# Reading the transposed input from HBM in a streaming-encoder layer: tiles 2 to 7 without TensorE's transposes

## The chip, the cores and the metric

The kernel runs on all 8 NeuronCores of one Trainium2 chip. Each core computes one of the 8 sequences of the batch, so the cores share nothing but the memory. The metric is the device time of one execution on the slowest core, in microseconds (us).

## The reference

The layer takes x (8 sequences, 4096 tokens, 1024 channels) in float32. Cut to what matters:

```
shift, scale, gate = split(silu(c) @ w_ada + b_ada)
h = rmsnorm(x, g_norm) * (1 + scale) + shift          # rmsnorm: x * rsqrt(mean(x*x, channels) + 1e-6) * gain
pv, pg, q, k, v, gg, a_low, mg_pool, mg_gla = split(h @ w_in)
y_pool = (group products of windowed means of pv, minus pv) * pool_scale * silu(pg)
log_a  = log_sigmoid(a_low @ w_alpha_up + b_alpha) / 16
y_gla  = rmsnorm per head(chunked gated linear attention(q, k, v, log_a)) * silu(gg)
merged = sigmoid(mg_pool) * (y_pool @ w_pool_out) + sigmoid(mg_gla) * (y_gla @ w_gla_out)
y = rmsnorm(x + gate * (merged @ w_out), g_final)
```

## The kernel before

A core works through its sequence in 8 tiles of 512 tokens, numbered 0 to 7; a tile has 4 row blocks of 128 tokens. Weights are bf16 and come in blocks of 1 MB (1024 rows by 512 columns). The first two tiles run together, so that each block that is read from the caller's float32 weights serves both (`pair_steps`); on the way a bf16 copy of each block goes to HBM (`wscr`). Tiles 2 to 7 (`tile_steps`) read 20 blocks each from there, through six places in SBUF; a block is asked for when the block six turns ahead of it has been used.

One list of steps, written out by hand, orders the work. Each engine walks the whole list and does its own part of each step, and semaphores hold the parts together. So where a step stands in the list says behind what it queues on every engine. SP issues nearly all DMAs and walks the list too: what it waits for at one step holds back all its later transfers. POOL issues the float32 weight loads of the first tiles.

The columns steps (`pg`, `pv`, `q`, `k`, `gg`, `mgp`, `wpo`, `mgg`, `wgo`, lines 519 to 530) are eight matmuls with 512 moving columns each, into one bank of PSUM. The rows steps (`v`, `wo`, lines 532 to 542) are sixteen matmuls into two banks. Six of the eight banks go round in the order of the list (`psum_turns`); TensorE waits until a bank's last user has been evicted. In a tile, the list `fill` holds 32 columns steps, numbered f = 0 to 31 (8 `gg`, 4 `mgp`, 4 `wpo`, 4 `mgp`, 4 `wpo`, 8 `mgg`), with the attention of the four row blocks (`S1`, `S2`, `on`, `oTp`, `yg`) set between them. After it stand 8 `wgo`, then `al`, `wo` and the decays (`up`, `us`, `ux`) of the next tile.

The normalised input h is wanted by every projection with the channels on the partitions, as hT (8 pieces of 128 channels by 512 tokens, bf16). Before, each tile's hT is made like this:

- `XL`: SP loads a row block of x, tokens on the partitions, into one of two buffers (line 1072).
- `XA`: ScalarE squares it and sums over the channels (line 687), POOL makes 1/rms of the sum (lines 1004 and 1006), VectorE multiplies the row block by it and writes bf16, `hn` (line 808).
- `XP`: TensorE transposes `hn`, eight 128x128 pieces for each row block (line 569), into four banks.
- `XF`: VectorE evicts the channel pieces 0 to 3 (line 826) and ScalarE the pieces 4 to 7 (line 693), with scale and shift, into hT.

For the next tile, `XA` stands at f = 4, 10, 15 and 22, and `XP` and `XF` at f = 29; for tile 2, `XA` stands at f = 58 and 61 and behind the first and fifth `wgo` of tile 0, and `XP` and `XF` behind the fifth `wgo` of tile 1. The first reader of hT is `al`, and every columns step of the next tile follows.

Of the kernel before, what the change touches and what calls it, by code (L numbers as in the profile page):

```python
# [8 lines left out]
F32 = mybir.dt.float32  # L9
# [7 lines left out]
T = 512  # L17
# [105 lines left out]
def pair_steps():  # L123
# [21 lines left out]
    for f, st in enumerate(fill):  # L145
        if f % 7 == 0 and f < 56:
            n = f // 7
            out.append(("S2", n // 4, n % 4))
            if n < 7:
                out.append(("S1", (n + 1) // 4, (n + 1) % 4))  # L150
        out.append(st)
        if f == 1:
            out += [("kTp", 1, 0), ("kTp", 1, 1)]
        if f % 7 == 2 and f < 56:
            out.append(("on", f // 28, f // 7 % 4))
        if f == 8:
            out += [("oTp", 0, 0), ("yg", 0, 0)]
        if f % 7 == 5 and 7 < f < 56:
            out += [("oTp", f // 28, f // 7 % 4), ("yg", f // 28, f // 7 % 4)]
        if f == 24:  # L160
            out.append(("gdg", 0, 0))
        if f == 27:
            out.append(("gb", 0, 0))
        if f == 53:
            out.append(("wso", 0, 0))
        if f in (30, 34, 38, 42):
            out.append(("xr", 0, (f - 30) // 4))
        if f in (44, 46):
            out.append(("XL", 2, (f - 44) // 2))
        if f in (58, 61):  # L170
            s = (58, 61).index(f)
            out += [("XA", 2, s), ("XL", 2, s + 2)]
        if f == 60:
            out.append(("wsg", 0, 0))
        if f == 62:
            out += [("wso", 0, 1), ("wsg", 0, 1)]
    for j in range(8):
        out.append(("wgo", 0, j))
        if j in (0, 4):
            out.append(("XA", 2, 2 + j // 4))  # L180
    out += [("xr", 1, s) for s in range(NSUB)]
    for j in range(8):
        out.append(("wgo", 1, j))
        if j == 4:
            out += [("XP", 2, s) for s in range(NSUB)] + [("XF", 2, 0)]
    out += [("wo", 0, 0), ("wo", 0, 1), ("al", 2, 0), ("wo", 0, 2), ("up", 2, 0), ("wo", 0, 3), ("us", 2, 0)]
# [7 lines left out]
def tile_steps(ti, NT):  # L194
# [31 lines left out]
    for f, (name, j) in enumerate(fill):  # L226
# [20 lines left out]
    out += [("wgo", ti, j) for j in range(8)]  # L247
# [90 lines left out]
def build_nc(NT):  # L338
# [6 lines left out]

    din("x", [NTOK, D])
    din("cols", [128, 54])
    din("w_blk", [len(NAMES), 128, 4096])
# [4 lines left out]
    y_out = nc.dram_tensor("y", [NTOK, D], F32, kind="ExternalOutput").ap()  # L353
    scr = nc.dram_tensor("wscr", [len(USE), 128, 8 * 512], BF16, kind="Internal").ap()
    order = steps(NT)
    bank, before, number = psum_turns(order)
# [15 lines left out]
    with ExitStack() as es:  # L372
# [24 lines left out]
        decay = [A.new([128, 4, NSUB], F32) for _ in range(2)]  # L397
        xt = [A.new([128, D], F32) for _ in range(2)]
        junk = A.new([128, D], BF16)
        hT = [A.new([128, 8, T], BF16) for _ in range(2)]  # L400
# [33 lines left out]

        hn = [A.view(offG + 2048 * i, [128, D], BF16) for i in range(4)]
        gate_bc = A.view(offQ, [128, D], F32)
        tmpG = [A.view(offG + 8192 + 2048 * i, [128, T], F32) for i in range(2)]
# [17 lines left out]
        names = ["m_" + k for k in KIND] + ["e_" + k for k in KIND]  # L455
        names += ["d_cols", "d_wup", "d_wal", "d_wpg", "d_gfin", "d_x0", "d_x1"] + ["d_xs%d" % n for n in range(8)]
        names += ["d_xr%d" % s for s in range(4)] + ["d_y%d" % s for s in range(4)] + ["d_yp%d" % s for s in range(4)]
        names += ["d_in_" + key for key in home] + ["d_keep_" + key for key in home if key not in ("q0", "y0", "m0")] + ["d_w%d" % i for i in range(NSLOT)]
        names += ["k_zero", "k_ident", "k_tri", "k_fill", "k_const", "k_sc", "k_nb", "k_g1", "k_mod", "k_diag"]
        names += ["m_XP", "x_sq", "x_mean", "x_rs", "x_hn", "x_hT", "x_hTa", "g_ln", "g_scan", "g_geb", "g_dec", "g_done", "s_bf",  # L460
                  "o_sq", "o_mean", "o_rs", "o_yg", "p_old", "p_hist", "p_add", "p_comb", "p_fix", "p_out", "w_tmp", "w_sg", "w_so",
# [30 lines left out]
        def tile_in(w, ti):  # L492

            w.wait_ge(S["x_hT"], 4 * (ti + 1))
            w.wait_ge(S["x_hTa"], 4 * (ti + 1))

# [174 lines left out]
        def scalar(eng):  # L671
            w = Once(eng)
            junk_by = (S["x_sq"], 0)
            for step, ti, i in order:
# [13 lines left out]
                elif step == "XF":  # L688
# [94 lines left out]
        def vector(eng):  # L783
            w = Once(eng)
            adds = {"n": 0}
            for step, ti, i in order:
# [3 lines left out]
                if step == "setup":  # L790
# [180 lines left out]
        def gpsimd(eng):  # L971
            w = Once(eng)
            for step, ti, i in order:
# [26 lines left out]
                elif step == "XA":  # L1000
                    w.wait_ge(S["x_sq"], n + 1)
                    w.wait_ge(S["x_hn"], n - 1)
                    rs = stat[:, 2 + n % 2:3 + n % 2]
                    eng.tensor_scalar(out=rs, in0=stat[:, n % 2:n % 2 + 1], scalar1=1.0 / D, scalar2=EPS, op0=ALU.mult, op1=ALU.add).then_inc(S["x_mean"], 1)
# [38 lines left out]
        def sync(eng):  # L1043
# [15 lines left out]
            for step, ti, i in order:  # L1059
# [3 lines left out]
                elif step == "XL":  # L1063
                    r0 = ti * T + i * 128
                    if n >= 8:
                        w.wait_ge(S["x_hn"], n - 1)
# [4 lines left out]
                    dst, there, _ = x_of(n)  # L1071
                    eng.dma_start(out=dst, in_=dr["x"][r0:r0 + 128, :]).then_inc(there, 16)
                elif step == "XF" and ti == 1:
                    eng.dma_start(out=gfin_bc, in_=dr["g_final"].rearrange("(o n) -> o n", o=1).to_broadcast([128, D])).then_inc(S["d_gfin"], 16)
# [74 lines left out]
def make_in_maps(inputs, NT, cores):  # L1149
# [17 lines left out]
    for b in cores:  # L1167
        m = dict(shared)
        m["x"] = f(inputs["x"][b, :NT * T])
        m["cols"] = f(np.concatenate([as_cols(a) for a in (  # L1170
            inputs["c"][b], inputs["g_norm"][0], b_ada[D:2 * D], b_ada[:D], inputs["pool_scale"][0], inputs["b_alpha"][0],
# [12 lines left out]
```

## Time and profile before

| | |
|---|---|
| median of 3 runs | 1304.8 us (1304.59 to 1304.93) |
| the profiled execution | 1304.67 us, span 1303.1 us on core 1 |
| spans of the 8 cores | 1298.4 to 1303.1 us |
| TensorE busy | 1238.6 us (95%) |
| VectorE, ScalarE, POOL busy | 664.6 us (51%), 528.5 us (41%), 159.9 us (12%) |
| DMA | 226.77 MB, 174 GB/s |

The span runs from the first to the last instruction of the slowest core. Engines: PE is TensorE's matmuls, PEld its weight loads, DVE VectorE, ACT ScalarE, SP the queue that issues DMAs. Matmuls are pipelined, so the duration of one (about 380 ns) is longer than the distance from one to the next; TensorE's time is read from the starts. "Idle before, releaser" names what an engine waited for and for how long.

### The profile page before, as it was taken

What the parts mean: (1) busy time and instruction counts of PE and PEld (TensorE: products, weight loads), DVE (VectorE), ACT (ScalarE), POOL (GpSimd) and SP (SyncE); (2) the same over time, 40 slices, a digit from 0 to 9 for tenths busy, and PEclk for the clock granted to TensorE, in tenths of its full rate; (3) what the DMA queues carried; (4) which work ended last, traced back from release to release, by engine and by line L of the source; (5) the groups of instructions that cost most, each with busy time, mean ns of one, the idle gap of its engine ahead of it and who ended that gap; (6) DMA issues with size and microseconds to landing.
All of it is one profiled execution on the core that took longest, in us unless ns stands there. A gap on an engine that the chain in (4) does not pass through costs nothing.

```text
span 1303.1 us, 19432 instructions; the slowest of 8 cores (1298.4 to 1303.1 us)
## 1 busy us (share of the span) xinstructions
PE 1238.6 (95%) x6628; PEld 602.8 (46%) x6628; DVE 664.6 (51%) x893; ACT 528.5 (41%) x1011; POOL 159.9 (12%) x295
## 2 busy tenths in 40 slices
PE   2679899999999999999999999999999999999996
PEld 1244445554444554445544455445544455444542
DVE  1158733444859244573447543583544734465335
ACT  1354056334153452536434354335525364343531
POOL 2201001111013010021101110021100111012001
PEclk9989899999999999999999999999999999999998
DMA  9999715957555554455625464265634555344631
GB/s 175 204 219 211 195 34 145 216 124 185 216 200 174 202 219 149 171 166 194 222 101 188 159 254 175 103 220 195 226 134 171 175 201 206 118 145 164 226 114 65
DMA packets 38432, 226.77 MB, mean 174 GB/s; under 512 B 4528, under 2 KB 4544, under 8 KB 17088
## 3 DMA queue, kind: packets, MB, share of 16 engines
q1 hardware_dynamic: 34272, 197.70, 42.5%
q0 software_dynamic: 4064, 27.84, 13.4%
q8 instruction: 55, 0.90, 0.3%
q14 instruction: 41, 0.34, 0.1%
HBM read 215.61 MB, written 37.75 MB: 194 GB/s over the span
## 4 chain that ended last, share of the span: by engine, by line
PE 84%; DVE 7%; DMA 5%; issue 2%; ACT 1%; POOL 0%; DVEq 0%; POOLq 0%; SPq 0%; ACTq 0%
PE ps L529 61%; PE ps L541 15%; DMA arena<-w_blk 3%; DMA arena<-x 2%; DVE arena L914 2%; PE ps L650 1%; PE ps L636 1%; PE ps L643 1%; PE ps L637 1%; DVE arena L956 1%; PE ps L577 1%; PE ps L569 1%; DVE arena L963 1%; DVE arena L919 1%; PE ps L615 1%
## 5 line engine op out<-in xcount | busy, mean ns | idle before, releaser
L529 PE MATMUL ps<-arena 128*128 128x512 bf16 x4096 | 902.0, 380 | 10.2 <-DMA arena<-w_blk 6.4
L529 PEld LDWEIGHTS ps<-arena 128*128 128x128 bf16 x4096 | 399.4, 98 | 482.9 <-issue 18.9
L541 PE MATMUL ps<-arena 128*128 128x512 bf16 x1024 | 227.7, 379 | 4.8 <-DVE arena L963 4.1
L541 PEld LDWEIGHTS ps<-arena 128*128 128x128 bf16 x1024 | 98.5, 98 | 125.8 <-issue 11.6
L914 DVE TENSOR_TENSOR arena<-arena 128x1024 f32<-128x1024 f32 (+3 forms) x80 | 98.9, 1236 | 50.3 <-ACT arena L768 43.0
L808 DVE TENSOR_SCALAR arena<-arena 128x1024 bf16<-128x1024 f32 x32 | 24.1, 753 | 129.5 <-POOL arena L1006 129.5
L724 ACT CAST arena<-ps 128x1024 bf16<-128x1024 f32 x32 | 32.4, 1013 | 142.0 <-PE ps L541 142.0
L881 DVE SCALAR_TENSOR_TENSOR arena<-arena,ps 128x256 f32<-128x256 f32 x128 | 53.0, 476 | 53.9 <-PE ps L643 53.9
L941 DVE TENSOR_TENSOR arena<-ps,arena 128x512 bf16<-128x512 f32 x64 | 44.1, 690 | 66.5 <-PE ps L529 66.2
L963 DVE TENSOR_TENSOR arena<-ps,arena 128x1024 f32<-128x1024 f32 x32 | 39.0, 1219 | 70.8 <-PE ps L541 70.8
L968 DVE SCALAR_TENSOR_TENSOR arena<-arena 128x1024 f32<-128x1024 f32 x32 | 40.8, 1281 | 63.2 <-POOL arena L1040 63.2
L753 ACT ACTIVATE arena<-ps 128x256 bf16<-128x256 f32 x128 | 47.3, 384 | 57.7 <-PE ps L637 57.7
L780 ACT ACTIVATE arena<-ps 128x512 bf16<-128x512 f32 x64 | 38.1, 597 | 75.4 <-PE ps L529 75.2
L1033 POOL COPY arena<-arena 128x32 f32<-128x32 f32 x32 | 21.0, 657 | 372.3 <-ACT arena L768 372.3
L768 ACT COPY arena<-ps 128x512 f32<-128x512 f32 x64 | 36.4, 590 | 70.6 <-PE ps L529 44.1
L756 ACT ACTIVATE arena<-arena 128x256 bf16<-128x256 f32 x128 | 54.5, 496 | 21.7 <-DVE arena L881 21.7
L956 DVE TENSOR_TENSOR arena<-ps,arena 128x512 f32<-128x512 f32 x64 | 44.2, 690 | 34.7 <-PE ps L529 24.4
L777 ACT ACTIVATE arena<-ps 128x512 bf16<-128x512 f32 x64 | 37.3, 595 | 59.8 <-PE ps L529 59.3
L897 DVE TENSOR_TENSOR arena<-ps,arena 128x1024 bf16<-128x1024 bf16 x32 | 22.0, 688 | 69.6 <-PE ps L650 67.8
L774 ACT ACTIVATE arena<-ps 128x512 bf16<-128x512 f32 x64 | 37.6, 600 | 44.0 <-PE ps L529 43.0
L743 ACT ACTIVATE arena<-ps 128x512 bf16<-128x512 f32 x64 | 36.8, 591 | 36.1 <-PE ps L529 35.6
L935 DVE SCALAR_TENSOR_TENSOR arena<-arena 128x512 bf16<-128x512 f32 x64 | 45.6, 753 | 5.5 <-DVE arena L919 4.8
(93 smaller groups left out, 941.9 us busy)
## 6 DMA issues: line engine op xcount, KB each, us to landing
arena<-wscr SPq DMA_DIRECT2D x120, 1024.0 KB, 5.7
arena<-x SPq DMA_DIRECT2D x64, 512.0 KB, 6.8
arena<-w_blk POOLq DMA_DIRECT2D x26, 1024.0 KB, 15.8
wscr<-arena SPq DMA_DIRECT2D x20, 1024.0 KB, 12.5
y<-arena SPq DMA_DIRECT2D x32, 512.0 KB, 6.0
arena<-w_pool_group POOLq DMA_DIRECT2D x1, 512.0 KB, 28.1
arena<-g_final SPq DMA_DIRECT2D x1, 512.0 KB, 38.5
arena<-w_al POOLq DMA_DIRECT2D x1, 32.0 KB, 23.8
```

What stands on the lines that cost most here:

```text
L529: r = eng.matmul(pb, lhsT=sl[:, k, c0:c0 + 128], rhs=rhs[:, k, :], start=(k == 0), stop=(k == 7))
L541: r = eng.matmul(pp[:, cb * 512:(cb + 1) * 512], lhsT=lhs[:, k, s * 128:(s + 1) * 128], rhs=sl[cb][:, k, :], start=(k == 0), stop=(k == 7))
L753: eng.activation(out=junk[:, hs], in_=pO[:, hs], func=AF.Square, accum_out=stat[:, c:c + 1]).then_inc(S["o_sq"], 1)
L756: eng.activation(out=S_bf[:, h, :], in_=A_f[:, h, :], func=AF.Copy, scale=decay[ti % 2][:, h, i:i + 1]).then_inc(S["s_bf"], 1)
L780: eng.activation(out=ypool[o][:, i, :], in_=ps1("mgg", ti, i), func=AF.Sigmoid).then_inc(S["e_mgg"], 1)
L881: r = eng.scalar_tensor_tensor(out=A_f[:, h, :], in0=A_f[:, h, :], scalar=dec[:, h:h + 1], in1=pD[:, h * 256:(h + 1) * 256], op0=ALU.mult, ...
L914: eng.tensor_tensor(out=dst[:, :, lo:528], in0=src[:, :, lo:528], in1=src[:, :, lo - m:528 - m], op=ALU.add).then_inc(S["p_add"], 1)
L935: r = eng.scalar_tensor_tensor(out=ypool[o][:, c, :], in0=out[:, dc, 16:528], scalar=cols[:, 32 + c:33 + c], in1=ypool[o][:, c, :], op0=AL ...
L941: eng.tensor_tensor(out=mrg[o][:, i, :], in0=ps1("wpo", ti, i), in1=mrg[o][:, i, :], op=ALU.mult).then_inc(S["e_wpo"], 1)
L956: eng.tensor_tensor(out=tmpG[i % 2], in0=ps1("wgo", ti, i), in1=ypool[o][:, i, :], op=ALU.mult).then_inc(S["w_tmp"], 1)
L963: eng.tensor_tensor(out=yy, in0=ps1("wo", ti, i, 2), in1=yy, op=ALU.add).then_inc(S["e_wo"], 1)
L968: eng.scalar_tensor_tensor(out=yy, in0=yy, scalar=stat[:, 36 + i:37 + i], in1=gfin_bc, op0=ALU.mult, op1=ALU.mult).then_inc(S["f_out"], 1)
```

## The change

For tiles 2 to 7, the caller also hands x over as `xT`, channels on the partitions (for each tile, 128 partitions with eight pieces of 512 tokens). `XP` and `XF` are gone for these tiles, and so is the product `hn`. Instead:

- `XA` still makes 1/rms of each row block (ScalarE, POOL). `XW`: SP stores the 128 numbers to HBM (`rscr`). `XB`: SP loads the 512 numbers of the tile back, sent to all 128 partitions (`rs_b`).
- `XT`: SP loads the pieces of xT, four buffers for eight pieces; the second four wait until ScalarE has read the first.
- `XG`, in two halves of four pieces: VectorE multiplies a piece by `rs_b` in place (float32), ScalarE applies scale and shift and writes the bf16 piece of hT.

`XA` moves to f = 3, 6, 10 and 13, `XB` stands at f = 18, `XG` at f = 24 and 29, `XT` at f = 4 and behind the first half. The four buffers lie where `hn` lay. Tiles 0 and 1 keep the transposes.

```diff
@@ pair_steps, for tile 2
-        if f in (44, 46):
-            out.append(("XL", 2, (f - 44) // 2))
-        if f in (58, 61):
-            s = (58, 61).index(f)
-            out += [("XA", 2, s), ("XL", 2, s + 2)]
+        if f in (38, 40):
+            out.append(("XL", 2, (f - 38) // 2))
+        if f in (44, 47, 51, 54):
+            s = (44, 47, 51, 54).index(f)
+            out += [("XA", 2, s), ("XW", 2, s)]
+            if s < 2:
+                out.append(("XL", 2, s + 2))
+        if f == 50:
+            out += [("XT", 2, k) for k in range(4)]
...
-        if j in (0, 4):
-            out.append(("XA", 2, 2 + j // 4))
+        if j == 0:
+            out.append(("XB", 2, 0))
+        if j == 6:
+            out += [("XG", 2, 0)] + [("XT", 2, k) for k in range(4, 8)]
...
-            out += [("XP", 2, s) for s in range(NSUB)] + [("XF", 2, 0)]
+            out.append(("XG", 2, 1))
@@ tile_steps
-        if nxt and f in (4, 10, 15, 22):
-            s = (4, 10, 15, 22).index(f)
-            out.append(("XA", ti + 1, s))
+        if nxt and f in (3, 6, 10, 13):
+            s = (3, 6, 10, 13).index(f)
+            out += [("XA", ti + 1, s), ("XW", ti + 1, s)]
             if s + 2 < NSUB:
                 out.append(("XL", ti + 1, s + 2))
+        if nxt and f == 4:
+            out += [("XT", ti + 1, k) for k in range(4)]
+        if nxt and f == 18:
+            out.append(("XB", ti + 1, 0))
+        if nxt and f == 24:
+            out += [("XG", ti + 1, 0)] + [("XT", ti + 1, k) for k in range(4, 8)]
...
         if nxt and f == 29:
-            out += [("XP", ti + 1, s) for s in range(NSUB)] + [("XF", ti + 1, 0)]
+            out.append(("XG", ti + 1, 1))
@@ scalar
+                elif step == "XG":
+                    for k in range(4 * i, 4 * i + 4):
+                        w.wait_ge(S["x_mul"], 8 * (ti - 2) + k + 1)
+                        r = eng.activation(out=hTt[:, k, :], in_=xch[k % 4], func=AF.Identity, scale=g1_col[:, k:k + 1], bias=shift_col[:, k:k + 1])
+                        r.then_inc(S["x_hTa"], 1)
@@ vector
-                elif step == "XA":
+                elif step == "XA" and ti < 2:
...
+                elif step == "XG":
+                    w.wait_ge(S["d_rb"], 16 * (ti - 1))
+                    for k in range(4 * i, 4 * i + 4):
+                        w.wait_ge(S["d_xc%d" % (k % 4)], 16 * (2 * (ti - 2) + k // 4 + 1))
+                        eng.tensor_tensor(out=xch[k % 4], in0=xch[k % 4], in1=rs_b, op=ALU.mult).then_inc(S["x_mul"], 1)
@@ gpsimd, XA: 1/rms goes to rsx[:, ti % 2, i] for ti >= 2, once d_rw shows its last store done
@@ sync
+                    if n >= 10:
+                        w.wait_ge(S["x_sq"], n - 1)
+                elif step == "XW":
+                    w.wait_ge(S["x_rs"], n + 1)
+                    w.wait_ge(S["d_rb"], 16 * (ti - 3))
+                    eng.dma_start(out=rscr[ti % 2, i * 128:(i + 1) * 128].rearrange("(p o) -> p o", o=1), in_=rsx[:, ti % 2, i:i + 1]).then_inc(S["d_rw"], 16)
+                elif step == "XB":
+                    w.wait_ge(S["d_rw"], 64 * (ti - 1))
+                    w.wait_ge(S["x_mul"], 8 * (ti - 2))
+                    eng.dma_start(out=rs_b, in_=rscr[ti % 2:ti % 2 + 1, :].to_broadcast([128, T])).then_inc(S["d_rb"], 16)
+                elif step == "XT":
+                    if i < 4:
+                        w.wait_ge(S["e_q"], done("q", ti - 1, 3))
+                    else:
+                        w.wait_ge(S["x_hTa"], 8 * (ti - 1) + i - 3)
+                    eng.dma_start(out=xch[i % 4], in_=dr["xT"][ti, :, i * T:(i + 1) * T]).then_inc(S["d_xc%d" % (i % 4)], 16)
```

## Rows read from the trace of the kernel before

**Rows 1.** The page: busy time of each engine, share of the span, and the DMA total.
```profile
PE 1238.6 (95%) x6628; PEld 602.8 (46%) x6628; DVE 664.6 (51%) x893; ACT 528.5 (41%) x1011; POOL 159.9 (12%) x295
...
DMA packets 38432, 226.77 MB, mean 174 GB/s; under 512 B 4528, under 2 KB 4544, under 8 KB 17088
```

**Rows 2.** TensorE's waits from 400 to 1303 us: us in total, times, longest.
```profile
PE ps L541 <- DVE arena L963: 3.3, 5, 0.9
```

**Rows 3.** Busy us (instructions) by stretch, then granted clock, DMA share, GB/s.
```profile
520.00:650.00 130.00, 129.42 (x671) 62.73 (x671) 66.02 (x83) 61.15 (x119) 17.93 (x32) 1.00 0.54 187
```

**Rows 4.** TensorE's timeline in tile 3: start us, us, line, operation, count.
```profile
612.69 7.07 PE L529 MATMUL ps<-arena 128*128 128x512 bf16 x32
...
635.42 13.98 PE L529 MATMUL ps<-arena 128*128 128x512 bf16 x64
...
651.40 1.95 PE L569 MATMUL ps<-arena 128*128 128x128 bf16 x32
653.19 17.43 PE L529 MATMUL ps<-arena 128*128 128x512 bf16 x80
670.55 1.89 PE L577 MATMUL ps<-arena 128*16 128x512 bf16 x8
```

**Rows 5.** TensorE's timeline around the first, the second and the last transposes.
```profile
305.55 38.15 PE L529 MATMUL ps<-arena 128*128 128x512 bf16 x176
343.96 1.95 PE L569 MATMUL ps<-arena 128*128 128x128 bf16 x32 [0.25 <-DVE arena L958]
...
500.23 1.89 PE L529 MATMUL ps<-arena 128*128 128x512 bf16 x8
502.55 15.70 PE L529 MATMUL ps<-arena 128*128 128x512 bf16 x72 [0.43 <-DVE arena L826]
...
1108.87 1.95 PE L569 MATMUL ps<-arena 128*128 128x128 bf16 x32
1110.65 17.43 PE L529 MATMUL ps<-arena 128*128 128x512 bf16 x80
```

**Rows 6.** Lines by form: busy us, mean ns of one, idle before, releaser.
```profile
L956 DVE TENSOR_TENSOR arena<-ps,arena 128x512 f32<-128x512 f32 x64 | 44.2, 690 | 34.7 <-PE ps L529 24.4 <-DVE arena L958 10.3
...
L780 ACT ACTIVATE arena<-ps 128x512 bf16<-128x512 f32 x64 | 38.1, 597 | 75.4 <-PE ps L529 75.2
...
L736 ACT ACTIVATE arena<-arena 128x1024 bf16<-128x1024 f32 x32 | 33.9, 1060 | 26.3 <-DVE arena L963 25.7
...
L808 DVE TENSOR_SCALAR arena<-arena 128x1024 bf16<-128x1024 f32 x32 | 24.1, 753 | 129.5 <-POOL arena L1006 129.5
L693 ACT ACTIVATE arena<-ps,arena 128x512 bf16<-128x512 bf16 x32 | 22.3, 778 | 39.4 <-PE ps L569 25.5 <-DVE arena L816 13.9
```

**Rows 7.** VectorE's timeline in the pair stage and in tile 3.
```profile
327.02 0.68 DVE L956 TENSOR_TENSOR arena<-ps,arena 128x512 f32<-128x512 f32 x1
...
346.52 1.90 DVE L826 TENSOR_SCALAR arena<-ps,arena 128x512 bf16<-128x512 bf16 x4
...
642.80 1.22 DVE L890 TENSOR_TENSOR arena<-ps,arena 128x1024 bf16<-128x1024 f32 x1
```

**Rows 8.** DMA issues of the whole run: count, KB each, median us to landing.
```profile
arena<-wscr SPq DMA_DIRECT2D x120, 1024.0 KB, 5.7
...
arena<-g_final SPq DMA_DIRECT2D x1, 512.0 KB, 38.5
...
arena<-cols SPq DMA_DIRECT2D x1, 27.0 KB, 2.3
```

**Rows 9.** The same, of the stretch from 540 to 690 us.
```profile
arena<-x SPq DMA_DIRECT2D x8, 512.0 KB, 7.3
```

**Rows 10.** Line 1109, the weight blocks of tiles 2 to 7.
```profile
DMA to landing us min/median/max: 4.7/5.7/15.6
```

**Rows 11.** Columns as in rows 3, the stretch in which g_final was loaded.
```profile
50.00:95.00 45.00, 37.56 (x218) 20.26 (x217) 19.32 (x28) 22.09 (x34) 4.38 (x10) 0.92 1.02 222
```

More of the change, by code:

```diff
@@ L346, in build_nc @@
     din("x", [NTOK, D])
+    din("xT", [NT, 128, 8 * T])
     din("cols", [128, 54])
@@ L354, in build_nc @@
     scr = nc.dram_tensor("wscr", [len(USE), 128, 8 * 512], BF16, kind="Internal").ap()
+    rscr = nc.dram_tensor("rscr", [2, T], F32, kind="Internal").ap()
     order = steps(NT)
@@ L398, in build_nc @@
         xt = [A.new([128, D], F32) for _ in range(2)]
+        rsx = A.new([128, 2, NSUB], F32)
+        rs_b = A.new([128, T], F32)
         junk = A.new([128, D], BF16)
@@ L435, in build_nc @@
         hn = [A.view(offG + 2048 * i, [128, D], BF16) for i in range(4)]
+        xch = [A.view(offG + 2048 * i, [128, T], F32) for i in range(4)]
         gate_bc = A.view(offQ, [128, D], F32)
@@ L456, in build_nc @@
         names += ["d_cols", "d_wup", "d_wal", "d_wpg", "d_gfin", "d_x0", "d_x1"] + ["d_xs%d" % n for n in range(8)]
+        names += ["d_xc%d" % k for k in range(4)] + ["d_rw", "d_rb"]
         names += ["d_xr%d" % s for s in range(4)] + ["d_y%d" % s for s in range(4)] + ["d_yp%d" % s for s in range(4)]
@@ L459, in build_nc @@
         names += ["k_zero", "k_ident", "k_tri", "k_fill", "k_const", "k_sc", "k_nb", "k_g1", "k_mod", "k_diag"]
-        names += ["m_XP", "x_sq", "x_mean", "x_rs", "x_hn", "x_hT", "x_hTa", "g_ln", "g_scan", "g_geb", "g_dec", "g_done", "s_bf",
+        names += ["m_XP", "x_sq", "x_mean", "x_rs", "x_hn", "x_hT", "x_hTa", "x_mul", "g_ln", "g_scan", "g_geb", "g_dec", "g_done", "s_bf",
                   "o_sq", "o_mean", "o_rs", "o_yg", "p_old", "p_hist", "p_add", "p_comb", "p_fix", "p_out", "w_tmp", "w_sg", "w_so",
@@ L492, in tile_in @@
         def tile_in(w, ti):
-            w.wait_ge(S["x_hT"], 4 * (ti + 1))
-            w.wait_ge(S["x_hTa"], 4 * (ti + 1))
+            if ti < 2:
+                w.wait_ge(S["x_hT"], 4 * (ti + 1))
+                w.wait_ge(S["x_hTa"], 4 * (ti + 1))
+            else:
+                w.wait_ge(S["x_hTa"], 8 * ti)
         def tensor(eng):
@@ L1001, in gpsimd @@
                     w.wait_ge(S["x_sq"], n + 1)
-                    w.wait_ge(S["x_hn"], n - 1)
-                    rs = stat[:, 2 + n % 2:3 + n % 2]
+                    if ti < 2:
+                        w.wait_ge(S["x_hn"], n - 1)
+                        rs = stat[:, 2 + n % 2:3 + n % 2]
+                    else:
+                        w.wait_ge(S["d_rw"], 64 * (ti - 3))
+                        rs = rsx[:, ti % 2, i:i + 1]
                     eng.tensor_scalar(out=rs, in0=stat[:, n % 2:n % 2 + 1], scalar1=1.0 / D, scalar2=EPS, op0=ALU.mult, op1=ALU.add).then_inc(S["x_mean"], 1)
@@ L1064, in sync @@
                     r0 = ti * T + i * 128
-                    if n >= 8:
+                    if n >= 10:
+                        w.wait_ge(S["x_sq"], n - 1)
+                    elif n >= 8:
                         w.wait_ge(S["x_hn"], n - 1)
@@ L1072, in sync @@
                     eng.dma_start(out=dst, in_=dr["x"][r0:r0 + 128, :]).then_inc(there, 16)
+                elif step == "XW":
[9 more added lines that the diff above has]
+                        w.wait_ge(S["e_q"], done("q", ti - 1, 3))
+                    else:
+                        w.wait_ge(S["x_hTa"], 8 * (ti - 1) + i - 3)
+                    eng.dma_start(out=xch[i % 4], in_=dr["xT"][ti, :, i * T:(i + 1) * T]).then_inc(S["d_xc%d" % (i % 4)], 16)
                 elif step == "XF" and ti == 1:
@@ L1169, in make_in_maps @@
         m["x"] = f(inputs["x"][b, :NT * T])
+        m["xT"] = f(m["x"].reshape(NT, T, 8, 128).transpose(0, 3, 2, 1).reshape(NT, 128, 8 * T))
         m["cols"] = f(np.concatenate([as_cols(a) for a in (
```

## The prediction

> Tiles are numbered 0 to 7 as in the program; "step f" is the f-th entry of a tile's list `fill`.
>
> **What bounds the kernel now.** I read the page's totals first: TensorE is busy for 95% of the span, VectorE for 51%, ScalarE for 41% [rows 1]. Busy time of TensorE is modelled, so I asked for its waits: between 400 and 1303 us the longest are 3.3 us in all, in five places, for line 963, the eviction of a `wo` row block [rows 2]. The stage table says the same of a steady stretch: 129.42 of 130 us busy at a clock of 1.00, that is 2.4 GHz, with VectorE at 66 us, ScalarE at 61 and the DMA engines at 0.54 [rows 3]. The timeline of TensorE then gives prices by start times. From 176 and 80 matmuls in one row each, (38.15 - 17.43) / 96 = 0.2158 us is the spacing of one 512-column matmul [rows 4, 5], so a step of eight is 1.727 us. The reader is to see that from tile 2 on TensorE issues without a gap and every other engine has room: TensorE's instruction stream is the time.
>
> **What goes.** The 32 transposes that tile 3's list holds for tile 4 start at 651.40 and the next matmul at 653.19, so this block holds TensorE for 1.79 us [rows 4]. The last of the six blocks costs 1110.65 - 1108.87 = 1.78 [rows 5], and the four others are like these two. Six blocks: 10.7 us. Two waits belong to the blocks alone. Ahead of the first one, 176 matmuls from 305.55 end at 305.55 + 176 x 0.2158 = 343.53, and it starts at 343.96, late by 0.43, because its PSUM banks waited for VectorE's line 958 [rows 5]. After tile 2's block, eight matmuls from 500.23 end at 501.96 and the next one starts at 502.55, late by 0.59, on the eviction in line 826 [rows 5]. Without the blocks these bank turns fall away: counted through `psum_turns`, each `mgg` and `wgo` bank then comes back after six turns, where some came back after three or four. Together 1.0 us. The bank turn that costs most, the second `wo` block behind the first one (line 963), is the same in the new count, so I leave its 3.3 us where it is.
>
> On the other engines go, for each tile, four `hn` products (line 808, 0.753 each) and four evictions (line 826, 1.90 together at 346.52) on VectorE, and four of line 693 (0.778 mean) on ScalarE [rows 6, 7].
>
> **What comes, beside TensorE.** VectorE gets eight 128x512 f32 products for each tile. The nearest row is line 956, 0.690 [rows 6]; half of line 808 (0.38) and line 890's 1024 columns (1.22 [rows 7]) are far bounds. 8 x 0.690 = 5.5 replaces 3.0 + 1.9 = 4.9 us. ScalarE gets eight 128x512 activations from SBUF; the nearest is line 693, 0.778, the bounds are half and all of line 736's 1024 columns, 0.53 and 1.06 [rows 6]. 6.2 replaces 3.1. Both have over 60 us idle in 130 [rows 3]; the price is 0 if nothing queues behind them for long. What does queue: in XG's first half (after step 24), ScalarE's sigmoid that frees the bank of step 25 for step 30; in its second half (after step 29), the sigmoid of step 30, whose bank `wgo` 4 needs. VectorE has the `wgo` evictions behind it.
>
> I put the clock of the tile on it. Steps 21 to 28 run from 635.42, so step 24 ends at 642.33; step 29 ends at 651.40 [rows 4]. VectorE finishes the `on` product at 642.80 + 1.22 = 644.02 [rows 7] and may start XG there. Four products and the activation behind the last end at about 644.02 + 2.76 + 0.1 + 0.78 = 647.7, the sigmoid (line 780, 0.60 [rows 6]) 0.8 later with its signal; the bank is wanted at 651.40. So 1/rms may reach all rows 2.9 us after 644.02, at 646.9, before TensorE sees it. The second four pieces of xT are issued as ScalarE frees the buffers, about 645.7 to 647.9; step 30's sigmoid must be done six steps after 651.40, at 661.8, and needs 2.3 us after the last landing (product, activation, sigmoid): they may take 11.6 us. The projection `al`, which reads the whole new hT, comes 670.55 - 653.19 = 17.4 us after step 29 and is later than both.
>
> The DMAs: for each tile eight loads of xT (256 KB each), four stores of 128 single numbers and one load of 2 KB to each of 128 rows, some 2.3 MB; six tiles make 14 MB on 227, 6% more [rows 1]; the DMA share in the steady stretch would go from 0.54 to about 0.57. SP issues 13 more. Its own waits (for `x_rs`, the stores, the freed buffers) hold back weight blocks queued behind it, but a block is issued five blocks, 5 x 4 x 1.727 = 34.5 us, ahead of its use and lands in 5.7 us (15.6 at worst) [rows 8, 10]: 19 us of cover even then. POOL keeps its two instructions, sooner.
>
> No row of before shows the way of 1/rms through HBM. It starts when the last store can be issued: x of the fourth row block is asked for after step 6 and lands some 7.3 us later [rows 9], and its squares stand behind step 13 in ScalarE's list; I take 621.0, past step 13's end at 612.69 + 32 x 0.2158 = 619.6 [rows 4]. From there to 646.9 are 25.9 us, less 1.3 for two issues and signals: 24.6 us for both landings. Bounds for one landing: 2.3 us, the 27 KB of `cols` on an empty queue, and 15.6, the longest of a weight block [rows 8, 10]; g_final, the only vector of before that is sent to all partitions, took 38.5, but at a DMA share of 1.02 [rows 8, 11]. I take 7.3 for each, the median of the x loads of this stretch [rows 9], as their traffic is the same: 14.6 together, hidden with 10 us left, price 0. The ends are 4.6 (price 0) and 31.2 (price 6.6 us in each of six tiles).
>
> One rule speaks against this step. These small transfers are issued between blocks of 1 MB on one queue, and a block took 5.7 us to land [rows 8]. The Trainium skill, "DMA: Bandwidth & Descriptors", section "Queues, rings and completion order", says that each DMA engine consumes the descriptors of a ring in order, so a store of four bytes has to wait for the block ahead of it. By that each of the two landings would be the block's time and its own, an estimate of about 8 us; 16 for both stays under the cover, and the rule speaks for rival B below. No run here shows it yet.
>
> The pair stage (tiles 0 and 1) has VectorE nearer to the edge: there it starts the `wgo` evictions only at 327.02 and ends that of tile 1's step 4 at 346.52, three microseconds after its matmuls (343.53) [rows 5, 7]. Two `hn` products (1.5) go from this run of work, two halves of XG come: step 5 would be evicted at 346.52 - 1.5 + 2.76 + 2.76 + 2 x 0.69 = 351.9. Its bank is wanted by the second `wo` block at 343.53 + 3 x 1.727 + 16 x 0.2158 = 352.2: price 0, with no room; 3 us if xT lands late there.
>
> **Sum.** The profiled execution took 1304.67 us (span 1303.1 and 1.6 around it). 1304.67 - 10.7 - 1.0 = 1293.0; the median of the runs is 0.1 above it, so 1293.1.
>
> **Rivals.**
> - A: the pair stage pays. VectorE, late in `wgo` [rows 7], gets the products on top and TensorE waits some 3 us there, once. For: no room as counted. Against: the `hn` products that stood in its way are gone. Time 1296 to 1299.
> - B, slower: 1/rms comes late. The two landings through HBM last over 24.6 us, VectorE stops at XG's first half, ScalarE behind it, and TensorE waits for step 25's bank, in all six tiles. It decides from 24.6 + 1.95 = 26.6 us on, where the gain of 11.7 / 6 for each tile is gone; at 31.2 it is 1293.1 + 6 x 6.6 = 1332.7. For: the 38.5 of g_final [rows 8]. Against: a share of 0.54 in the steady stretch, not 1.02 [rows 3, 11].
> - C, no change: TensorE's time is not what is saved, since another engine sets the pace of a tile. VectorE's two products for a `wgo` step, 1.38 [rows 6], fit under 1.727, and rows 2 show no other wait; time 1304.8.
> - D: the wait on line 963 (3.3 in five places) goes as well, as TensorE meets VectorE at another moment: 1289.8.
>
> **How the numbers follow.** Forecast 1291.5 to 1296: 0.74. A 0.09, B 0.08, C 0.05, D 0.04. The measurement tells 0.2%, 2.6 us, from no change. Faster: 0.74 + 0.09 + 0.04 = 0.87; same 0.05; slower 0.08. The range 1291 to 1299.5 holds the forecast and A; B, C and D lie outside.
>
> **What would show it.** Right: line 569 has 64 transposes left instead of 256, the tile period falls from (1110.65 - 653.19) / 3 = 152.5 us by 1.8, TensorE has no waits but line 963's, and VectorE's wait ahead of XG is short in each half. Wrong: a wait of TensorE on ScalarE's line 780 around steps 30 to `wgo` 4 (B, or late xT), on VectorE at `wo` of tile 0 (A), or VectorE idle for the DMA of 1/rms by many microseconds.

## The result: 1549.0 us, and the profile after

The changed kernel takes 1549.0 us (median of five runs, 1546.9 to 1552.4); the kernel before, run beside it, takes 1304.6 (1304.5 to 1304.9). The ratio is 1.188, with a 95% interval of 1.186 to 1.190. The forecast was 1293.1. What follows reads the profiled execution of 1546.85 us, whose span is 1545.2. Its cores don't agree: 0, 1, 6 and 7 take 1544 to 1545 us, cores 2 to 5 take 1440 to 1454. In the four other executions the short cores are others (0, 1, 4 and 5 in one, 0 and 1 in another) or none. Medians and ratios of the experiments below leave out executions in which one die ran longer at a lower granted clock.

The page of after answers to [rows 1]. First the busy time of each engine, then the granted clock in 40 slices, the DMA total, the chain that ended last by engine, and the DMA issues (count, KB each, median us to landing):

```profile
PE 1264.0 (82%) x6436; PEld 602.3 (39%) x6436; DVE 665.9 (43%) x893; ACT 540.0 (35%) x1035; POOL 155.0 (10%) x295
...
PEclk9999999968899878998799987999969997799999
...
DMA packets 49664, 240.94 MB, mean 156 GB/s; under 512 B 8848, under 2 KB 8864, under 8 KB 28320
...
PE 54%; DMA 33%; DVE 5%; issue 3%; SPq 2%; ACT 1%; POOL 1%; DVEq 0%; POOLq 0%; ACTq 0%
...
arena<-wscr SPq DMA_DIRECT2D x120, 1024.0 KB, 7.7
arena<-x SPq DMA_DIRECT2D x64, 512.0 KB, 15.5
```

TensorE has 192 instructions fewer and is busy for 82% of the span instead of 95%; the engines beside it are busy for about as long as before (VectorE 665.9 us instead of 664.6, ScalarE 540.0 instead of 528.5). The bytes rose by 6%, as counted; but 33% of the chain is now DMA, and a load of x lands in 15.5 us (median of the whole run) where the stretch of [rows 9] had 7.3. TensorE's waits from 300 us on answer to [rows 2]: us in total, times, longest.

```profile
PE ps L552 <- ACT arena L808: 146.2, 8, 28.0
PE ps L673 <- DVE arena L924: 39.5, 5, 12.4
PE ps L552 <- DVE arena L992: 17.2, 1, 17.2
PE ps L647 <- ACT arena L805: 15.7, 5, 5.0
PE ps L564 <- DVE arena L997: 3.5, 6, 0.6
```

The long wait is that for line 808, the sigmoid that was line 780 before. One follows it back on the timelines of tile 3's stage, in which tile 4's input is made: TensorE first (start, us, line, operation, count, and in brackets the idle time ahead with what ended it), then ScalarE, VectorE and SP's DMA queue:

```profile
772.79 20.22 PE L552 MATMUL ps<-arena 128*128 128x512 bf16 x80 [20.36 <-ACT arena L808]
792.94 1.89 PE L600 MATMUL ps<-arena 128*16 128x512 bf16 x8
...
985.56 1.89 PE L600 MATMUL ps<-arena 128*16 128x512 bf16 x8
```

```profile
725.74 1.06 ACT L710 ACTIVATE arena<-arena 128x1024 bf16<-128x1024 f32 x1 [15.25 <-DMA arena<-x]
...
769.24 2.93 ACT L721 ACTIVATE arena<-arena 128x512 bf16<-128x512 f32 x4 [25.19 <-DVE arena L862]
...
781.43 2.93 ACT L721 ACTIVATE arena<-arena 128x512 bf16<-128x512 f32 x4 [6.85 <-DVE arena L862]
```

```profile
768.45 2.50 DVE L862 TENSOR_TENSOR arena<-arena 128x512 f32<-128x512 f32 x4 [24.82 <-DMA arena<-rscr]
```

```profile
706.13 1.26 SPq L1117 DMA_DIRECT2D rscr<-arena  x1
...
711.12 0.33 SPq L1117 DMA_DIRECT2D rscr<-arena  x1
...
728.00 0.32 SPq L1117 DMA_DIRECT2D rscr<-arena  x1
...
759.52 0.32 SPq L1121 DMA_DIRECT2D arena<-rscr  x1
...
770.13 2.43 SPq L1127 DMA_DIRECT2D arena<-xT  x4
```

Line 600 is `al`, the first matmul that reads the new tile: its starts give the tile period, 985.56 - 792.94 = 192.6 us, where before had 152.5. Line 721 is XG on ScalarE: the four activations of its first half, at 769.24, end 25.19 us of waiting for VectorE's products (line 862), and these wait for the broadcast of 1/rms. The broadcast (line 1121) is issued at 759.52, 31.5 us behind the last store (line 1117, 728.00): SP waits for the four stores. Over the six tiles this gap is 27.6 to 36.6 us on this core. And the last store itself is late, because the x it depends on came late (15.25 us of idle on ScalarE).

What the DMA engines do in that stretch stands in the DMA view, 690 to 780 us, in 40 slices of 2.25 us: busy tenths, then GB/s, and the median landing of a load of x. The second pair is the same two rows of another kernel, which differs in the stores alone (experiment e3 below), at the same place of tile 3's stage (590 to 650 us, slices of 1.5 us):

```profile
DMA  9009855799997339997753669535429699999999
GB/s 86 0 15 22 18 18 35 183 211 214 29 18 18 15 86 330 302 164 22 18 16 18 140 158 246 20 9 18 18 44 240 93 284 96 291 348 348 249 181 310
...
arena<-x SPq DMA_DIRECT2D x5, 512.0 KB, 33.1
```

```profile
DMA  7989899997889999769920798989860089689987
GB/s 224 240 273 279 257 404 437 317 300 152 168 210 381 427 385 289 183 169 366 399 107 8 213 382 322 276 117 333 347 279 14 0 180 410 150 262 313 113 306 320
```

Four times, as often as there are stores, some four slices (9 us) follow one another in which the engines move about 18 GB/s, with a busy share of up to 0.9: in these stretches the loads of x, xT and the weight blocks that stand on the queue behind a store hardly move. Where the second pair shows 0.9, the engines move 240 to 437.

### The profile page after: what moved, and what is told of

Its sections match the earlier page's. It is cut to its first block, busy times and chain, and to the rows that moved or that the text cites. A ratio compares the mean times of both kernels' runs of the same rounds, so it can differ in the third digit from the quotient of the medians.

```text
span 1545.2 us, 19237 instructions; the slowest of 8 cores (1440.5 to 1545.2 us)
## 1 busy us (share of the span) xinstructions
PE 1264.0 (82%) x6436; PEld 602.3 (39%) x6436; DVE 665.9 (43%) x893; ACT 540.0 (35%) x1035; POOL 155.0 (10%) x295
## 4 chain that ended last, share of the span: by engine, by line
PE 54%; DMA 33%; DVE 5%; issue 3%; SPq 2%; ACT 1%; POOL 1%; DVEq 0%; POOLq 0%; ACTq 0%
PE ps L552 37%; PE ps L564 13%; DMA arena<-x 13%; DMA rscr<-arena 13%; DMA arena<-rscr 4%; DMA arena<-w_blk 2%; DVE arena L948 2%; SPq L1127 1%; SPq L1117 1%; PE ps L600 1%; DMA arena<-xT 1%; DVE arena L953 1%; ACT arena L721 1%; DVE arena L997 1%; POOL arena L1044 1%
## 5 line engine op out<-in xcount | busy, mean ns | idle before, releaser
L552 PE MATMUL ps<-arena 128*128 128x512 bf16 x4096 | 927.0, 388 | 173.8 <-ACT arena L808 146.2
L552 PEld LDWEIGHTS ps<-arena 128*128 128x128 bf16 x4096 | 405.5, 100 | 668.8 <-issue 218.9
L564 PE MATMUL ps<-arena 128*128 128x512 bf16 x1024 | 227.6, 379 | 4.2 <-DVE arena L997 3.5
L564 PEld LDWEIGHTS ps<-arena 128*128 128x128 bf16 x1024 | 98.5, 98 | 125.1 <-issue 10.5
L862 DVE TENSOR_TENSOR arena<-arena 128x512 f32<-128x512 f32 x48 | 30.6, 688 | 202.9 <-DMA arena<-rscr 162.7
L721 ACT ACTIVATE arena<-arena 128x512 bf16<-128x512 f32 x48 | 35.4, 804 | 215.0 <-DVE arena L862 215.0
L710 ACT ACTIVATE arena<-arena 128x1024 bf16<-128x1024 f32 x32 | 33.7, 1052 | 178.3 <-DMA arena<-x 178.2
L924 DVE TENSOR_TENSOR arena<-ps,arena 128x1024 bf16<-128x1024 f32 x32 | 39.1, 1220 | 83.2 <-POOL arena L1052 83.2
L673 PE MATMUL ps<-arena 128*128 128x128 bf16 x256 | 21.5, 233 | 39.5 <-DVE arena L924 39.5
L802 ACT ACTIVATE arena<-ps 128x512 bf16<-128x512 f32 x64 | 37.5, 601 | 44.5 <-PE ps L552 43.6
L771 ACT ACTIVATE arena<-ps 128x512 bf16<-128x512 f32 x64 | 36.8, 591 | 35.8 <-PE ps L552 35.4
## 6 DMA issues: line engine op xcount, KB each, us to landing
arena<-x SPq DMA_DIRECT2D x64, 512.0 KB, 15.5
arena<-xT SPq DMA_DIRECT2D x48, 256.0 KB, 15.5
```

The costliest lines, as they stand in the source:

```text
L552: r = eng.matmul(pb, lhsT=sl[:, k, c0:c0 + 128], rhs=rhs[:, k, :], start=(k == 0), stop=(k == 7))
L564: r = eng.matmul(pp[:, cb * 512:(cb + 1) * 512], lhsT=lhs[:, k, s * 128:(s + 1) * 128], rhs=sl[cb][:, k, :], start=(k == 0), stop=(k == 7))
L721: r = eng.activation(out=hTt[:, k, :], in_=xch[k % 4], func=AF.Identity, scale=g1_col[:, k:k + 1], bias=shift_col[:, k:k + 1])
L924: eng.tensor_tensor(out=on[i % 2].rearrange("p (h v) -> p h v", v=256), in0=ps1("O", ti, i, 2).rearrange("p (h v) -> p h v", v=256), in1=r ...
```

## The experiments

The theory, S: the 24 stores cost the time. Each writes 128 numbers of four bytes, one from each partition, side by side into 512 bytes of HBM, and holds up all the core's DMA engines. It has two forms, the number of small packets, or that they lie side by side. Rivals: the round trip through HBM is too long in itself; the broadcast to 128 rows is dear; the added traffic of xT delays all the rest. The edits are to the changed kernel if nothing else is said. e1 to e4 ran first, then the f kernels, then the h kernels; the kernel before took 1303.2, 1305.4 and 1305.1 us beside them (medians). Where no number of runs is given, it is one run. e1, e2, e3, f3, f4, h1 and h2 send a constant or a fill in place of 1/rms; f1, f2 and h3 compute the whole layer, as do e4 and h4.

**e1: no stores.** XB sends what a fill at the start left.

```diff
-  eng.dma_start(out=rscr[ti % 2, i * 128:(i + 1) * 128]..., in_=rsx[:, ti % 2, i:i + 1]).then_inc(S["d_rw"], 16)
-  w.wait_ge(S["d_rw"], 64 * (ti - 1))              # XB
+  w.wait_ge(S["d_fill"], 16)                       # XB
+  eng.dma_start(out=rscr, in_=dr["xT"][0, 0:2, 0:T]).then_inc(S["d_fill"], 16)    # at the start
```

> The changed kernel without the 24 stores of 1/rms. SP still waits for 1/rms where each store stood, the broadcast load and all xT loads stay; rscr is filled once at the start with numbers of x, so 1/rms is left out. Theory S (each store of 128 single numbers to HBM stops all DMA engines of the core for 10 to 18 us; nothing else of the change costs anything): 1293 to 1297 us, no wait of TensorE on line 808's sigmoid. Rival L (the longer queue is the cost: xT in rows of 2 KB and the round trip's second half make every load late): still over 1400 us. Rival M (stores and loads share it): 1310 to 1400.

Measured: 1303.8 us (10 runs), a ratio of 1.000 (0.999 to 1.001) to before. So 245 us go with the stores, but the time is above the 1293 to 1297 that theory S gave, and still 11 above the forecast. Most of that lies at the start, where the fill is: TensorE's first 512-column block begins at 55.81 instead of the 45.94 of before.

```profile
55.81 4.42 PE L552 MATMUL ps<-arena 128*128 128x512 bf16 x10 [13.53 <-DMA arena<-w_blk]
```

f4 repeats the run without this fill, to see whether the 9.9 us are the experiment's own.

**e2: the same stores, 512 bytes apart**, with e1's fill.

```diff
+  rspread = nc.dram_tensor("rspread", [2, T, 128], F32, kind="Internal").ap()
-  eng.dma_start(out=rscr[ti % 2, i * 128:(i + 1) * 128]..., in_=rsx[:, ti % 2, i:i + 1])
+  eng.dma_start(out=rspread[ti % 2, i * 128:(i + 1) * 128, 0:1], in_=rsx[:, ti % 2, i:i + 1])
```

> The changed kernel, but each of the 128 numbers of a store goes to an address of its own, 512 bytes from the next, in place of 4 bytes from the next; the broadcast load reads a block filled at the start (1/rms left out), and waits for the stores as before. Theory S-line (the writes of one store fall into the same few hundred bytes of HBM and are done one after the other there): the stores land in a few us, time within 10 us of the run without stores. Theory S-small (any 4-byte write to HBM is slow, wherever it falls): like the changed kernel, 1450 to 1560 us. Rival L: like the changed kernel, too.

Measured: 1304.3 us, as e1, whose fill and late start it shares. As many packets of four bytes as in after cost nothing against e1: their number alone is not it.

**e3: as many bytes to the same place, as one row.**

```diff
-  out=rscr[ti % 2, i * 128:(i + 1) * 128].rearrange("(p o) -> p o", o=1), in_=rsx[:, ti % 2, i:i + 1]
+  out=rscr[ti % 2, i * 128:(i + 1) * 128].rearrange("(o n) -> o n", o=1), in_=identf[0:1, :]
```

> The changed kernel, but each store writes 128 numbers of one partition (a constant row, so 1/rms is left out) to the same 512 bytes of rscr as one contiguous row, at the same place and with the same waits; the broadcast load reads it back. Theory S (either form): the round trip lands in under 15 us, time within 10 us of the run without stores. Rival L and the theory that a round trip through HBM is slow by itself: over 1400 us, with VectorE waiting for the broadcast load by tens of us in each tile.

Measured: 1292.8 us, the forecast of the change within 0.3. The waits that SP's list holds, the order of the queue, the round trip and the broadcast are all in it. The last store is issued at 614.98, the broadcast at 622.05: the store landed within 7.1 us, where after took 31.5.

```profile
614.98 0.24 SPq L1118 DMA_DIRECT2D rscr<-arena  x1
...
622.05 0.32 SPq L1122 DMA_DIRECT2D arena<-rscr  x1
...
640.16 2.44 SPq L1128 DMA_DIRECT2D arena<-xT  x4
```

```profile
815.17 1.89 PE L600 MATMUL ps<-arena 128*16 128x512 bf16 x8
...
965.75 1.89 PE L600 MATMUL ps<-arena 128*16 128x512 bf16 x8
```

The tile period is 150.6 us. The rivals round trip, broadcast and xT fall with this run.

**e4: the stores alone, in the kernel before.** SP issues the 24 stores there, and nothing reads them.

```diff
+  elif step == "XA" and ti >= 2:                   # on SP
+      w.wait_ge(S["x_rs"], n + 1)
+      eng.dma_start(out=rscr[ti % 2, i * 128:(i + 1) * 128]..., in_=identf[:, 0:1]).then_inc(S["d_rw"], 16)
```

> The kernel before (transposes and all) with 24 stores of 128 single numbers (one constant a partition) to adjacent 4-byte addresses in HBM added where 1/rms of tiles 2 to 7 is made; nothing reads them. Theory S: DMA packets of several us beside each store, x row blocks and weight blocks that land 10 to 18 us later, SP waiting; time 1305 to 1400, by how much the prefetch covers. Rival L: 1304 to 1306, no long packets.

Measured: 1420.3 us, 117 more than before, and more than the 1305 to 1400 that was expected. x lands in 19.2 us, a weight block in 10.2 instead of 5.7 [rows 8], and TensorE now waits for weight blocks (the issues of the run, then the longest waits):

```profile
arena<-wscr SPq DMA_DIRECT2D x120, 1024.0 KB, 10.2
arena<-x SPq DMA_DIRECT2D x64, 512.0 KB, 19.2
...
PE ps L542 <- DMA arena<-wscr: 67.7, 5, 16.5
PE ps L530 <- DVE arena L959: 14.9, 2, 7.7
```

The stores do it by themselves. In after, where the broadcast and XG depend on them, they cost about twice as much (245 us, by e1).

**h4: e4 with the stores 512 bytes apart** (`rscr` as [2, T, 128], one number of each 128).

> The kernel before with the 24 added stores of 128 single numbers, now 512 bytes apart (adjacent ones made it 1420 us). Theory S-line: 1304 to 1308 us, no wait of TensorE on weight blocks. If single numbers to HBM are slow at any distance: 1380 to 1430.

Measured: 1304.9 us, no change from before. A store lands in 2.5 us, x in 7.4.

```profile
rscr<-arena SPq DMA_DIRECT2D x24, 0.5 KB, 2.5
...
arena<-x SPq DMA_DIRECT2D x64, 512.0 KB, 7.4
```

e4 and h4 differ in the addresses alone: 117 us against none, each to the kernel before beside it.

**f4: e1 with a clean fill** (issued in tile 1's step XF, from the identity in SBUF).

> The changed kernel without the stores, once more, with the fill of the broadcast block (a constant, 1/rms left out) moved from the start to behind tile 1's transposes. If the 10 us that the first run without stores lacked came from its fill at the start (its first block of matmuls began 9.9 us later than before): 1292 to 1295 us. If they are a cost of the change itself: 1302 to 1305.

Measured: 1295.6 us (4 runs), ratio 0.992 (0.990 to 0.994), of which 1292 to 1295 had been expected. TensorE's first 512-column block begins at 46.08 again, so most of e1's excess was the fill's. The tile period is 150.6; the pair stage has a wait that the forecast put at nothing:

```profile
PE ps L552 <- DVE arena L992: 3.0, 1, 3.0
```

**f3, h1, h2: how far apart?** e2's edit with a clean fill, and 64, 16 and 512 bytes from number to number.

> The changed kernel with the numbers of a store 64 bytes apart (512 apart had no cost); the broadcast load reads a constant block filled after tile 1's transposes, so 1/rms is left out. If writes are held up only within 64 bytes: as with the run without stores, 1292 to 1296 us. If they are held up within a larger piece of memory (some KB): 1310 to 1500.

> The changed kernel with the numbers of a store 16 bytes apart (a store covers 2 KB in place of 512 bytes); the broadcast load reads a constant block, 1/rms is left out. If writes hold each other up only within 64 bytes: each 64 bytes take 4 writes in place of 16, stores land in some 8 to 12 us, time 1295 to 1320. If within 512 bytes: 32 writes a piece in place of 128, like 1/4 of the loss, 1340 to 1370. If the number of single writes counts and not the place: 1450 and more (the 64- and 512-byte runs already speak against it).

> The run with the numbers 512 bytes apart once more, with the constant block filled behind tile 1's transposes and not at the start (1/rms is left out): 1293 to 1297 us if the 10 us that the first such run lacked came from the fill; 1302 to 1305 if the small stores cost them.

Measured: 1300.4, 1305.9 and 1301.3 us. The shortest, median and longest landing of the 24 stores, and TensorE's wait in the pair stage, first for 16, then for 64, then for 512 bytes:

```profile
DMA to landing us min/median/max: 4.5/10.6/25.2
...
PE ps L553 <- DVE arena L993: 10.7, 1, 10.7
```

```profile
DMA to landing us min/median/max: 4.2/7.5/24.2
...
PE ps L553 <- DVE arena L993: 6.9, 1, 6.9
```

```profile
DMA to landing us min/median/max: 2.2/6.6/23.7
...
PE ps L553 <- DVE arena L993: 4.5, 1, 4.5
```

The period of the steady tiles is 150.6 in all three (151.4 once, in h1); only the pair stage pays. At 16 bytes the worst is gone already. That doesn't tell how large the piece of memory is within which the writes hold each other up: 16 bytes apart, a piece of 64 bytes and one of 512 both take a quarter of the writes that they took side by side, so the two ranges expected for h1 don't follow from the two sizes. f3 (1292 to 1296) and h2 (1293 to 1297) were expected lower and missed by 4 us each, in the pair stage. The number of packets is not shown to be the reason: e2 has the same stores as h2, and its pair stage takes 194.3 us, h2's 199.8.

**f1: side by side in SBUF, then one row to HBM.**

```diff
-  eng.dma_start(out=rscr[ti % 2, i * 128:(i + 1) * 128]..., in_=rsx[:, ti % 2, i:i + 1])
+  eng.dma_start(out=rrow[0:1, ti % 2, i * 128:(i + 1) * 128], in_=rsx[:, ti % 2, i:i + 1])
+  eng.dma_start(out=rscr[ti % 2:ti % 2 + 1, :], in_=rrow[0:1, ti % 2, :])      # XB, ahead of the broadcast
```

> The changed kernel with 1/rms sent by another way: each store writes its 128 single numbers side by side into one row of SBUF in place of HBM; one contiguous store takes the 2 KB row to HBM, and the broadcast load reads it back. Theory S-line in its form for HBM alone: the 24 stores of single numbers cost nothing, 1293 to 1297 us. Rival: single numbers written side by side are slow in any memory, 1400 us and more. Third way: the extra hop makes 1/rms late by a few us in each tile, 1300 to 1330.

Measured: 1298.8 us, between the ranges expected, period 150.6. The same 128 numbers of four bytes, side by side but in SBUF, land in 6.4 us (median); the pair stage waits 4.6.

**h3: TensorE turns the four columns into four rows of 512 bytes**, which are stored and sent.

```diff
+  eng.matmul(ps1("RT", ti, 0)[0:4, 0:128], lhsT=rsx[:, ti % 2, :], rhs=identf, start=True, stop=True)   # step 16
+  eng.dma_start(out=rscr[ti % 2].rearrange("(s p) -> s p", p=128), in_=rrow[0:4, :])                    # XB
```

> A whole kernel with the way through HBM kept, but as rows: TensorE turns the four columns of 1/rms of a tile into four rows (one f32 matmul against the identity, four columns by 128), ScalarE copies them to SBUF, one store of four rows of 512 bytes takes them to rscr, and the broadcast load is as in the changed kernel. Theory S-line: 1292.8 us (the run with constant rows) and about 0.3 us of TensorE a tile, 1293 to 1297. If the wait of TensorE for the last 1/rms at step 16 shows: up to 1310. If the way through HBM is slow by itself: over 1400.

Measured: 1300.6 us (6 runs), ratio 0.997 (0.996 to 0.998). The period, 151.0, is as expected; the time is not. The pair stage is 3 us longer than before's (197.3 against 194.1), and line 1004, a `wgo` eviction, holds TensorE for 5.0 us in four places.

**f2: no HBM at all.** VectorE spreads 1/rms on diagonals, as bf16 and a bf16 rest, and a matmul of ones by each sends it to every row.

```diff
+  eng.tensor_scalar(out=dhi[:, i, :], in0=identf, scalar1=rs, scalar2=None, op0=ALU.mult)                  # VectorE, XA
+  eng.scalar_tensor_tensor(out=dlo[:, i, :], in0=identf, scalar=rs, in1=dhi[:, i, :], op0=ALU.mult, op1=ALU.subtract)
+  eng.matmul(pb, lhsT=onesb, rhs=dhi.rearrange("p s t -> p (s t)"), start=True, stop=False)               # step 18
+  eng.matmul(pb, lhsT=onesb, rhs=dlo.rearrange("p s t -> p (s t)"), start=False, stop=True)
+  eng.copy(out=rs_b, in_=ps1("RB", ti, 0))                                                               # ScalarE
```

> A whole kernel that sends 1/rms to all rows without HBM: VectorE makes diagonals of it (a bf16 part and its rest), two matmuls of 512 columns against ones sum them into one PSUM bank, ScalarE copies it to SBUF; all else as in the changed kernel. Theory: 1292.8 us (the run with row stores) and 6 x 2 x 0.216 = 2.6 us of matmuls, 1295 to 1297. If the diagonals on VectorE (eight small instructions a tile) delay its evictions: up to 1302. If the gain of the transposes was not TensorE's time at all: 1304.

Measured: 1294.9 us (3 runs), ratio 0.992 (0.990 to 0.994): the version that beats both the kernel before and the one after. Its period is 967.07 - 816.06 = 151.0, the two matmuls (2 x 0.2158 by [rows 4, 5]) over e3's, and the pair stage has no long wait:

```profile
816.06 1.89 PE L609 MATMUL ps<-arena 128*16 128x512 bf16 x8
...
967.07 1.89 PE L609 MATMUL ps<-arena 128*16 128x512 bf16 x8
```

```profile
PE ps L566 <- DVE arena L1019: 3.5, 6, 0.6
PE ps L566 <- DVE arena L1014: 0.4, 1, 0.4
```

The first `al` of each tile gives the account of all this (the slowest core, us between the starts of `al` in tiles 1 and 2, which is the pair stage, 2 and 3, and 4 and 5). In before and in f2 all eight cores have these times; in the kernels that load 1/rms from HBM the pair stage differs by core (by 2 to 8 us without after's stores, by 15 in after):

```
kernel            1 to 2   2 to 3   4 to 5
before            194.1    160.3    152.7
after             242.9    196.7    192.6
e3 one row        194.9    157.5    150.6
f2 ones           192.3    157.9    151.0
f4 no stores      197.2    157.5    150.6
h3 rows           197.3    157.9    151.0
h2 512 bytes      199.8    157.5    150.6
f1 row in SBUF    199.5    157.5    150.6
f3 64 bytes       201.7    157.5    150.6
h1 16 bytes       206.8    157.5    150.6
e4 before+stores  229.0    160.3    169.8
```

## Why the prediction was wrong

**The step that failed** is the way of 1/rms through HBM: "I take 7.3 for each, the median of the x loads of this stretch, as their traffic is the same: 14.6 together." In the stage shown, the last store took 31.5 us to the issue of the broadcast, and a broadcast 9.1 (median of six): 40.6, over the 24.6 that were free and over the upper end of 31.2. The broadcast was near its price, and `g_final`'s 38.5 was rightly set aside for it. The store was not, and its upper bound of 15.6 fails as well as its value: the gap is 27.6 us or more in each of the six tiles. All the rows for the bounds (2.3, 7.3, 15.6) are of loads, and the trace of before holds no store of single numbers. The sum also took a store to cost only itself. It holds up its neighbours: x of the next row block, xT and the weight blocks stand behind it, x lands in 15.5, and so the next store starts late too. So the price of lateness was not the landing minus the cover.

**Rival B** named the mechanism, the place (XG's first half, then line 808's sigmoid), and the point from which it decides. Its price of up to 6.6 us a tile was too small, and its chance of 0.08 rested on the same bounds: the tile period is 192.6 against e3's 150.6, 42 us. Between 793 and 985.5 us TensorE waits for 37.2 of them (25.9 for line 808, 6.2 for line 924, 4.5 for line 805, 0.6 for line 997, which e3 has too). Part of the rest is that TensorE runs slower behind such a wait: between 942 and 966 us the trace shows no matmul and a granted clock of 0.58, and the 80 matmuls behind it take 18.78 us, where 80 at a clock of 1.00 took 17.43 [rows 4]. First the stretch (columns as in [rows 3]), then the matmuls:

```profile
942.00:966.00 24.00, 0.00 (x0) 0.00 (x0) 3.10 (x5) 2.70 (x4) 0.00 (x0) 0.58 1.04 133
```

```profile
966.85 18.78 PE L552 MATMUL ps<-arena 128*128 128x512 bf16 x80 [25.85 <-ACT arena L808]
```

Over the whole span, after is 1545.2 - 1291.2 = 254 us longer than e3; the waits from 300 us on are 222.5 against 6.5, 216 of it. The other 38 were not taken apart; slow matmuls like these are in them.

**The rule cited** from the Trainium skill, "DMA: Bandwidth & Descriptors", section "Queues, rings and completion order", was used in one direction only, the store behind the block, for an estimate of 8 us a landing. e3 doesn't speak against it, with at most 7.1 for the store and 8.0 for the broadcast (median of six). What after shows is the other direction, the blocks behind the store: 33.1 us for a load of x between 690 and 780. By that order a block behind a store waits as well, and how long depends on what the store takes on the engines.

**Steps that held.** e3 is the change with the bad stores alone taken out, and its 1292.8 us against 1293.1 test the rest of the sum. Its span is 11.9 us under that of before, where 11.7 were forecast. The period fell from 152.5 to 150.6, by 1.9; a block of 32 transposes was put at 1.79. That the total comes so near is in part luck: e3's pair stage is 0.8 us longer than before's, where the forecast had it 2.2 shorter (1.79 and the wait of 0.43), and of these 3.0 us, 1.9 come back between the `al` of tiles 0 and 1 (99.8 us against 101.7), where the two lists are the same and the cores of before alone range from 97.0 to 102.0. Taken over the eight cores, the mean span falls by 10.6. Of the two bank waits the one on line 826 is gone with tile 2's transposes; the other, on a `wgo` eviction, has its like under rival A. The wait on line 963 stays (as line 997: 3.5 in six places in after, as in f2), so D is out, and C with the fall of the period. VectorE's product takes 0.688 (put at 0.690), ScalarE's activation 0.804 on the page of after (put at 0.778; four in a row take 2.93):

```profile
L862 DVE TENSOR_TENSOR arena<-arena 128x512 f32<-128x512 f32 x48 | 30.6, 688 | 202.9 <-DMA arena<-rscr 162.7 <-DMA arena<-xT 40.0
```

This row also shows where VectorE stood in after: 162.7 us for 1/rms, 40.0 for xT. In e3, with SP's waits for the stores in its list, TensorE waits for no weight block from 300 us on: the cover of 34.5 us held there.

**Rival A** named the right place for the wrong reason. The pair stage was counted "price 0, with no room". In the kernels that send 1/rms over HBM without after's stores, and in f4, which loads a constant in its place, TensorE waits from 300 us on for `wgo` evictions, 3.0 us in all in e3, 3.9 in f4, 5.0 in h3 and 11.1 in h1; in f2, where 1/rms comes from a matmul, 0.4. The timelines of VectorE tell which step is late, first f4, then f2:

```profile
341.13 2.50 DVE L862 TENSOR_TENSOR arena<-arena 128x512 f32<-128x512 f32 x4 [7.55 <-DMA arena<-rscr]
```

```profile
335.45 2.49 DVE L884 TENSOR_TENSOR arena<-arena 128x512 f32<-128x512 f32 x4
```

It is XG's first half. In f4 it stands 7.55 us for the broadcast, and the next `wgo` evictions queue behind it; the same wait is 5.2 us in e3, 5.8 in h3, 9.0 in h2, 11.4 in f3 and 15.3 in h1. In f2 there is none, and its pair stage is 1.8 us shorter than before's. So the products on top, A's reason, cost next to nothing, and what costs is B's: 1/rms comes late, once, in a stage for which the prediction had not counted its way. The broadcast stands behind tile 0's first `wgo` there, and even without stores (f4) it is too late.

**What stays open.** Why four-byte stores side by side are so dear was not taken apart. The same page of the Trainium skill, section "Specifications", says that a transfer below 512 bytes makes the DMA engine read, modify and write. It is a guess that 128 such writes into one piece of memory then have to follow one another. The runs agree so far as stores 16 bytes apart land in 10.6 us and 512 bytes apart in 6.6. Side by side in SBUF, which that sentence does not single out, they land in 6.4, and no run shows what the engines do in the 9 us. Nor was it tried why some cores lose 100 us more than others: in the profiled execution the gap between last store and broadcast is 27.6 to 36.6 us on cores 0, 1, 6 and 7 and 15.1 to 30.7 on cores 2 to 5, and the short cores come in pairs (0 and 1, 2 and 3, and so on).

## What to carry to other kernels

A transfer has to be priced by the shape it has on both sides, and where no row of the profile has that shape, its cost is unknown on both ends: the store of a column as single numbers is not a small load. Before a column of numbers goes through HBM, turn it on chip: two matmuls of ones by a diagonal sent it to all rows for 0.4 us of TensorE a tile, and the change then gained 0.8% where it had lost 19%. When it has to go through HBM, ask in every stage by when it is wanted, the first one too. And when a small transfer joins a queue, ask not only when it lands, but what is queued behind it and whether its own next input is.

## What the runs showed of the hardware

- 24 stores of 128 four-byte numbers, one from each partition, cost a kernel that doesn't read them 117 us when the numbers lie side by side in HBM (e4), and nothing when they lie 512 bytes apart (h4).
- The DMA engines' busy share says little of what they move: 0.9 in a slice of after with 18 GB/s, and 0.9 in one of e3 with 437.
- A copy of 4 KB from HBM to HBM at the start of the program put off TensorE's first 512-column block by 9.9 us (e1; 46.08 us without it in f4, 45.94 in before); why was not looked into.
- In an idle stretch of 24 us TensorE's granted clock was 0.58, near the level of 1.2 GHz, and the matmuls behind it were slow (80 in 18.78 us, not 17.43), so a late transfer cost more than its wait.
